# Fourteen adaLN items of an encoder layer computed on VectorE

### What does this kernel compute?

```python
mod = (silu(c) @ w_ada + b_ada).reshape(bsz, 9, 1024)
x = sandwich(x, swiglu(w_gate1, w_up1, w_down1), mod[:, 0], mod[:, 1], mod[:, 2], 0.5)
x = sandwich(x, hybrid_mixer,                    mod[:, 3], mod[:, 4], mod[:, 5], 1.0)
x = sandwich(x, swiglu(w_gate2, w_up2, w_down2), mod[:, 6], mod[:, 7], mod[:, 8], 0.5)

def sandwich(x, y_fn, shift, scale, gate, weight):
    h = rms_norm(x, g_pre) * (1.0 + scale) + shift
    y = rms_norm(y_fn(h), g_post)
    return x + weight * gate * y
```

### Which lines change?

The four items of the first sub-layer's shift and scale stay on TensorE; the fourteen others leave it. Their weights are stored transposed on the host, so that a partition holds one output's 1024 weights, four outputs of it per item. At the start the silu vector is spread to a row of 1024 on all partitions (`SCB`, in a buffer that is used only later) by eight matmuls with a broadcast left operand and two copies on ScalarE. An item is then four `tensor_tensor_reduce` on VectorE, 128 x 1024 each, a product with a sum along the row, and one add of the bias. In the gate and up phase the items stand at units 16 to 27, two products to a unit. In the down projection an item's first half stands before the post-norm of the tile before, and its second half behind that post-norm, between the square and the scaling of the next pre-norm. `make_gg` is split into `gg_col` on VectorE and a later `gg_row`; the four table operations and the last gate row move into the mixer's projections.

```diff
-    wada_d = din("w_ada", [18, 128, 8, 512]).ap()
+    wada_d = din("w_ada", [4, 128, 8, 512]).ap()
+    wadat_d = din("w_adat", [14, 128, 4096]).ap()
...
+        S.op('dve', lambda e: e.tensor_copy(out=SCW, in_=SC[:].unsqueeze(2).broadcast_to([128, 8, 128])),
+             reads=[("sc",)], writes=[("scw",)])
+        for b in range(2):
+            def fn(e, b=b):
+                ins = None
+                for k in range(4):
+                    ins = e.matmul(PS[6 + b][:, k * 128:(k + 1) * 128], lhsT=SCW[:, 4 * b + k, :], rhs=IDENTB[:],
+                                   start=True, stop=True)
+                return ins
+            S.op('pe', fn, reads=[("scw",), ("identb",)], writes=[ps_key(6 + b)])
+            S.op('act', lambda e, b=b: e.copy(out=SCB[:, b * 512:(b + 1) * 512], in_=PS[6 + b][:]),
+                 reads=[ps_key(6 + b)], writes=[("scb",)])
...
-    def ada_item(i, hh):
+    def ada_dot(i, hh, cc):
         idx = plans[0][("ada", i, hh)]
-        ada_mm(rbuf(ring_slot[idx]), ring_keys(idx), i, hh)
-        ring_release(idx)
+        w = rbuf(ring_slot[idx]).rearrange("p k c -> p (k c)")[:, cc * 1024:(cc + 1) * 1024]
+        c0 = i * 8 + hh * 4 + cc
+        S.op('dve', lambda e: e.tensor_tensor_reduce(
+            out=w, in0=w, in1=SCB, scale=1.0, scalar=0.0, op0=ALU.mult, op1=ALU.add, accum_out=ADOT[:, c0:c0 + 1]),
+            reads=ring_keys(idx) + [("scb",)], writes=ring_keys(idx) + [("adot", c0)])
+        if cc == 3:
+            cs = slice(i * 8 + hh * 4, i * 8 + hh * 4 + 4)
+            S.op('dve', lambda e: e.tensor_tensor(out=MODT[:, cs], in0=ADOT[:, cs], in1=COLA[:, cs], op=ALU.add),
+                 reads=[("adot", c0 - q) for q in range(4)] + [("cola",)], writes=[("modt", i, hh)])
+            ring_release(idx)
+
+    def ada_dots(i, hh, half):
+        for cc in (2 * half, 2 * half + 1):
+            ada_dot(i, hh, cc)
...
-        for n, i in enumerate((15, 16, 19, 20, 24, 25)):
-            a.setdefault(i, []).append(lambda n=n: ada_item(2 + n // 2, n % 2))
-        a[17] = [gates]
-        a[26] = [lambda: make_gmod(1)]
+        for n, i in enumerate((16, 18, 20, 22, 24, 26)):
+            for half in range(2):
+                a.setdefault(i + half, []).append(lambda n=n, half=half: ada_dots(2 + n // 2, n % 2, half))
+        a[19].append(lambda: gg_col(0, 0.5))
+        a[21].append(gates)
+        a[27].append(lambda: make_gmod(1))
...
-            ada_item(5 + t // 2, t % 2)
-            if t == 1:
-                make_gg(1, 1.0)
-            if t == 5:
+            for n, half in {0: ((0, 0), (0, 1), (1, 0)), 7: ()}.get(t, ((t + 1, 0),)):
+                ada_dots(5 + n // 2, n % 2, half)
+            if t == 2:
+                gg_row(1, 7)
+            if t == 6:
                 make_gmod(2)
-            if t == 7:
-                make_gg(2, 0.5)
-            if 3 <= t < 7:
-                table_op(t - 3)
 
         def after(t):
             if t < TPH - 1:
-                front(X[:, t, :], [("X", t)], t % 2)
+                c3 = front_square(X[:, t, :], [("X", t)])
+            if hf == 0 and t < 7:
+                ada_dots(5 + (t + 1) // 2, (t + 1) % 2, 1)
+                if t == 0:
+                    gg_col(1, 1.0)
+                if t == 6:
+                    gg_col(2, 0.5)
+            if t < TPH - 1:
+                front_scale(X[:, t, :], [("X", t)], t % 2, c3)
```

More of the change, by code:

```diff
@@ L215, in build_nc @@
     MODT = COLA[:, 0:72]
+    ADOT = sb("ADOT", [128, 72], F32)
     GMOD = sb("GMOD", [128, 3, 8], F32)
@@ L234, in build_nc @@
     GT = YB[0:8, 0:256].bitcast(F32)
+    SCB = KBP[:, 0:2, :].rearrange("p a b -> p (a b)")
+    SCW = KBP[:, 2:4, :].rearrange("p a (b m) -> p (a b) m", m=128)
     JNK = SG[:].bitcast(BF16)[:, 0, :]
@@ L334, in ada @@
         def ada(i, hh, slot=None):
-            add(("ada", i, hh), full(wada_d[2 * i + hh]), slot)
+            n = 2 * i + hh - 4
+            add(("ada", i, hh), lambda slot: (rbuf(slot).rearrange("p k c -> p (k c)"), wadat_d[n]), slot)
         for g in range(11):
@@ L455, in make_gmod, with gg_col @@
              reads=[("modt", 3 * s + 1, 0), ("modt", 3 * s + 1, 1), ("colb",)], writes=[("gmod", s)])
-    def make_gg(s, wgt):
+    def gg_col(s, wgt):
         gi = 3 * s + 2
@@ L461, in make_gg, with gg_row @@
              reads=[("modt", gi, 0), ("modt", gi, 1), ("colb",)], writes=[("gc",)])
-        S.op('pe', lambda e: e.transpose(out=PS[7][0:8, 0:128], in_=GC[:], identity=IDENT[:]),
-             reads=[("gc",), ("ident",)], writes=[ps_key(7)])
-        S.op('dve', lambda e: e.tensor_copy(out=GT, in_=PS[7][0:8, 0:128]), reads=[ps_key(7)], writes=[("yb", 0)])
+    def gg_row(s, bank):
+        S.op('pe', lambda e: e.transpose(out=PS[bank][0:8, 0:128], in_=GC[:], identity=IDENT[:]),
+             reads=[("gc",), ("ident",)], writes=[ps_key(bank)])
+        S.op('dve', lambda e: e.tensor_copy(out=GT, in_=PS[bank][0:8, 0:128]), reads=[ps_key(bank)], writes=[("yb", 0)])
         dma_sp(ggd[s], GT, [("ggd", s)], reads=[("yb", 0)], ch=("ggd", s))
@@ L770, in mixer @@
                     back(1, 7, 1, 4)
+                if hf == 0 and tag == ("win", 1) and g == 0:
+                    gg_row(2, 5)
+                if hf == 0 and n in (1, 3, 5, 7):
+                    table_op(n // 2)
                 proj_T(tag, g, dst3, g, b0 + g, name, 0, (2, 3, 1, 0)[n % 4])
@@ L1169, in save_kv @@
                 (VBP[:], VB[:, 4:8, :], [("VB", t) for t in range(4, 8)] + [("vbones",)]))):
-            dma_sp(dst, src, [("kvp", i)], reads=keys, ch=("kv", i), regions=("R2",))
+            dma_sp(dst, src, [("kvp", i)] + {1: [("scb",), ("scw",)]}.get(i, []), reads=keys, ch=("kv", i),
+                   regions=("R2",))
     wd_late = {7: [8], 8: [9], 9: [10]}
@@ L1179, in gates @@
         def gates():
-            make_gg(0, 0.5)
+            gg_row(0, 7)
             load_gg(0)
@@ L1289, in build_nc @@
     es.close()
+    mybir.codegen_inst_isa_subclasses(nc)
     return nc
@@ L1321, in down @@
         return np.ascontiguousarray(f(inp[a])[0].reshape(11, 2, 128, 1024).transpose(0, 2, 1, 3))
+    w_ada = f(inp["w_ada"])[0]
+    w_adat = np.ascontiguousarray(w_ada[:, 2048:].reshape(D, 14, 4, 128).transpose(1, 3, 2, 0)).reshape(14, 128, 4096)
     shared = {
-        "w_ada": cols(f(inp["w_ada"])[0], 512), "b_ada": f(inp["b_ada"])[0].reshape(72, 128),
+        "w_ada": cols(w_ada[:, 0:2048], 512), "w_adat": w_adat, "b_ada": f(inp["b_ada"])[0].reshape(72, 128),
         "g_pre": np.ascontiguousarray(g_pre), "g_post": np.ascontiguousarray(g_post),
```

### Where does the old version spend its time?

The page is one execution under the profiler, slowest core; times in us unless marked ns, Lnnn a source line. Parts: engine busy times, 40 slices in busy tenths (PEclk is TensorE's granted clock), DMA queues, the critical chain, the costliest instruction groups (busy, mean ns, idle before and its releaser), DMA issues.

```text
span 1337.5 us, 21760 instructions; the slowest of 8 cores (1332.2 to 1337.5 us)
## 1 busy us (share of the span) xinstructions
PE 1272.5 (95%) x7941; PEld 606.3 (45%) x7941; DVE 456.9 (34%) x835; ACT 445.2 (33%) x902; POOL 188.0 (14%) x394
## 2 busy tenths in 40 slices
PE   2699999999999999999999999999999999999997
PEld 1344444554454444444444444444445444444443
DVE  2132112453463455212442212244135455512132
ACT  2241111333666552211432111143366654311111
POOL 3011101221121112101320001011011111200000
PEclk9999999999999999999999999999999999999999
DMA  9998977748236339983448674401613234999111
GB/s 176 172 202 152 171 120 122 137 84 150 41 57 134 73 66 167 173 158 131 149 152 167 113 126 85 78 1 34 109 27 66 53 67 93 164 165 160 32 48 63
DMA packets 32096, 148.25 MB, mean 111 GB/s; under 512 B 3274, under 2 KB 8567, under 8 KB 20344
## 3 DMA queue, kind: packets, MB, share of 16 engines
q0 software_dynamic: 26128, 129.64, 54.6%
q1 hardware_dynamic: 5864, 17.22, 3.8%
HBM read 258.36 MB, written 8.40 MB: 199 GB/s over the span
## 4 chain that ended last, share of the span: by engine, by line
PE 91%; DMA 4%; ACT 1%; issue 1%; DVE 1%; POOL 0%; DVEq 0%; ACTq 0%; another core or an unknown queue 0%; POOLq 0%
PE psall L677 21%; PE psall L636 17%; PE psall L639 17%; PE psall L786 10%; PE psall L712 6%; PE psall L988 4%; PE psall L885 3%; DMA RING<-w_gu 3%; PE psall L726 2%; PE psall L923 2%; PE psall L895 2%; PE psall L667 1%; DMA R<-w_ada 1%; PE psall L525 1%; PE psall L437 1%
## 5 line engine op out<-in xcount | busy, mean ns | idle before, releaser
L677 PE MATMUL psall<-R 128*128 128x512 bf16 x1320 | 288.6, 379 | 0.0
L636 PE MATMUL psall<-HT,RING 128*128 128x512 bf16 x928 | 220.9, 381 | 7.2 <-DMA RING<-w_gu 5.3
L646 DVE TENSOR_TENSOR R<-SG,psall 128x512 bf16<-128x512 f32 x136 | 93.5, 687 | 383.2 <-ACT SG L644 356.9
L639 PE MATMUL psall<-HT,RING 128*128 128x512 bf16 x928 | 219.9, 380 | 0.0
L644 ACT ACTIVATE SG<-psall 128x512 f32<-128x512 f32 x136 | 81.2, 597 | 376.6 <-PE psall L639 376.5
L677 PEld LDWEIGHTS psall<-R 128*128 128x128 bf16 x1320 | 128.3, 98 | 151.3
L786 PE MATMUL psall<-HT,RING 128*128 128x512 bf16 x640 | 146.9, 379 | 1.0 <-ACT HT L509 0.9
L636 PEld LDWEIGHTS psall<-HT,RING 128*128 128x128 bf16 x928 | 90.5, 98 | 116.5 <-issue 9.8
L639 PEld LDWEIGHTS psall<-HT,RING 128*128 128x128 bf16 x928 | 91.1, 98 | 110.3 <-issue 1.4
L901 ACT ACTIVATE R<-psall 128x512 bf16<-128x512 f32 x202 | 107.1, 599 | 44.1 <-PE psall L895 30.6
L561 ACT ACTIVATE SG<-psall 128x1024 bf16<-128x1024 f32 x32 | 32.8, 1024 | 188.6 <-PE psall L677 188.6
(11 more groups left out here) (131 smaller groups left out, 1051.5 us busy)
## 6 DMA issues: line engine op xcount, KB each, us to landing
RING<-w_gu POOLq DMA_DIRECT2D x53, 1024.0 KB, 9.9
R<-w_down POOLq DMA_DIRECT2D x44, 512.0 KB, 16.8
R<-w_ada POOLq DMA_DIRECT2D x10, 1024.0 KB, 20.5
RING<-w_in POOLq DMA_DIRECT2D x10, 1024.0 KB, 9.9
RING<-w_ada POOLq DMA_DIRECT2D x8, 1024.0 KB, 10.0
out<-X SPq DMA_DIRECT2D x16, 512.0 KB, 2.6
R<-w_gu POOLq DMA_DIRECT2D x5, 1024.0 KB, 54.9
X<-x POOLq DMA_DIRECT2D x8, 512.0 KB, 27.6
```

Of the source, the lines that this page charges most:

```text
L636: e.matmul(PS[bG][:], lhsT=rb[:, k, jj * 128:(jj + 1) * 128], rhs=HT[:, k, tb * 512:(tb + 1) * 512], start=(k == 0), stop=(k == 7))
L639: ins = e.matmul(PS[bU][:], lhsT=rb[:, k, 256 + jj * 128:256 + (jj + 1) * 128], rhs=HT[:, k, tb * 512:(tb + 1) * 512], start=(k == 0), sto ...
L646: S.op('dve', (lambda e, bU=bU, sgi=sgi, j=j, tb=tb: e.tensor_tensor(out=AT[:, tb, j, :], in0=SG[:, sgi, :], in1=PS[bU][:], op=ALU.mult)), ...
L677: ins = e.matmul(PS[bk][:], lhsT=AT[:, t // 4, j, (t % 4) * 128:(t % 4 + 1) * 128], rhs=WD[:, j, hh * 512:(hh + 1) * 512], start=(j == 0), ...
```

### How fast was the old version?

| | us |
|---|---|
| time, median of 3 runs (lowest to highest) | 1338.79 (1337.23 to 1339.17) |
| the profiled execution's own time | 1339.02 |
| its span on the slowest core | 1337.5 |
| TensorE matmuls (PE) busy | 1272.5 (95%) |
| TensorE weight loads (PEld) busy | 606.3 (45%) |
| VectorE (DVE) busy | 456.9 (34%) |
| ScalarE (ACT) busy | 445.2 (33%) |
| GpSimd (POOL) busy | 188.0 (14%) |
| chain that ended last: PE, DMA, the rest | 91%, 4%, 5% |

### What happened to the run time?

About level: a run takes 0.42% less time than it did.

The changed kernel takes 1333.4 us (median; the lowest 1332.06 us) against 1338.98 us before in the same series. The ratio is 0.9958 with a 95% interval of 0.9948 to 0.9968: faster by 5.6 us, a third of the forecast gain and outside the range, whose lower and upper ends were 1314 and 1332 us.

What follows compares the result with a forecast made beforehand. TensorE was taken to bound the first gate and up phase and the down projection. Items, waits and clock, 11.2 + 4.6 + 1.5 = 17.3 us, would mostly be saved, giving 1321 us, range 1314 to 1332 us.

Steps and rivals of the forecast that it cites:

- in gate and up two units leave room for four products: Gate and up phase: VectorE has room in two units for 4 products with a sum.
- most of 17.3 us is saved: TensorE, gate and up and down projection: 11.2 us of items, 4.6 us of waits and 1.5 us of lowered clock mostly go.
- The price of a product: VectorE: a 128x1024 bf16 product with a sum costs about a two-operand pass, 1.23 us, so an item some 5 us.
- The strongest case for a slower kernel: VectorE: a product takes 2 us, 12.4 us per tile against 10.7, setting both phases' pace; about 1348 us; slower had 0.10.
- The gain of the items on TensorE: Gate and up and down projection: fourteen items of 0.80 us leave TensorE, 11.2 us, with 4.6 us of waits they cause.
- two waits of 0.69 us: Down projection: TensorE's 0.69 us wait for the gate column and one more like it go.
- 1.78 and 1.40 us of waits: Gate and up phase: TensorE's waits for the gate column, 1.78 us, and a late slice of w_ada, 1.40 us, go.
- some 1.5 us of clock: Gate and up phase, after the 1.40 us pause: some 1 to 2 us of lowered TensorE clock go, summed as 1.5.
- the wait for a late slice: Gate and up phase: TensorE's 1.40 us wait for a late slice of w_ada goes.
- The fit in the down projection: Down projection: VectorE has 9.4 us of work in a tile of about 9.8 us; fits narrowly, banks give a tile of slack.

### Why was the prediction wrong?

- **The outcome and its main cause.** The kernel became 5.6 us faster (1338.98 to 1333.4 us), where 17.8 us were forecast (1338.79 to 1321 us). The missing time is mostly a pause of TensorE, 3.4 to 6.8 us in sum on each core, in the first gate and up phase, with a granted clock of 0.86 in the 25 us around its end on the slowest core; together they cost 7.6 us. The cause is the load queue, not VectorE's work. The six items there share two slots. A slot is now released by VectorE's fourth product, which stands two or three units later, instead of by TensorE's matmuls, and the queue, which the program works off in order, stood empty for 11 us. The fifth item went out at 135.0 instead of 125.2 us and landed at 150.7 instead of 141.9 us. VectorE waited 8.43 us for it at the head of its queue, with the products behind it that free TensorE's banks.
- **What shows it.** With a third slot, the same products at the same units, the kernel took 1327.27 us, and TensorE no longer waited for VectorE in that phase. With the fifth and sixth item's products two units later, and the loads as late as in the changed kernel, it took 1325.23 us, and the phase ended 7.6 us earlier than in the changed kernel (mean of the cores). With all six items ahead of a gate and up weight in the queue it took 1328.62 us. With these six items put back on TensorE it took 1333.87 us, no slower than the whole change.
- **The step that failed** is the sentence that in gate and up two units leave room for four products, with the conclusion that most of 17.3 us is saved; 9.5 us of that sum belong to the gate and up phase, and 0.4 us came. It weighed VectorE's work against the time of a unit, and that sum was right: with a third slot the same work fits and delays nothing. It never asked when the slots of the weights come free. It counted the waits in that phase as time that goes, and put at nothing the waits that VectorE would take over for the same weights: 12.5 us on the slowest core, 8.43 us of it for the fifth item, at which the slowest core of the kernel before had not waited at all. VectorE came to that item at 142.4 us, TensorE had taken it at 142.56 us; only the load was later.
- **The price of a product was right.** Forecast from a two-operand pass of 1.23 us, it measured 1.22 us and an accumulator read of 0.08 us. The strongest case for a slower kernel, a product of 2 us, did not happen. Its time of 1348 us was not added up either: eight tiles of 12.4 instead of 10.7 us alone would give about 1352 us.
- **The gain of the items on TensorE was right in kind.** 0.80 us for each of eight items and two waits of 0.69 us make 7.8 us in the down projection; it became 6.7 us shorter (87.44 to 80.76 us, means over the cores). In the gate and up phase 4.8 us of items, 1.78 and 1.40 us of waits and some 1.5 us of clock make 9.5 us. With the last two items later the time to the down projection became 8.0 us shorter (213.35 to 205.37 us), so most of that gain was there to be had. The rest is mostly a matter of the core: the wait for a late slice, forecast at 1.40 us from the slowest core, stood on three of the eight cores only (1.0 to 1.4 us), and the granted clock from 150 to 175 us was 0.95 on the slowest core and 1.00 on the seven others. The items and the 1.78 us alone make 6.6 us, and counted from unit 14 the phase became 7.4 us shorter.
- **The fit in the down projection was a little too optimistic.** It was put at 9.4 us of VectorE's work in a tile of about 9.8 us. In the last four tiles a tile took 10.29 us, against about 10.0 us where VectorE did not hold it up. VectorE's work in such a tile adds up to 9.7 us, and waiting is part of its cycle too: the scaling stood 0.62 us for a GpSimd value that the products themselves had slowed. No run takes that wait away.
- **The mixer was left out.** From there on the changed kernel takes 0.8 us longer in the mean of the cores, and TensorE waits 0.8 to 1.0 us on each core for VectorE, which is still at the last tile's post-norm when the mixer begins; the kernel before has no such wait. So in the means the forecast 17.3 us went as follows: 6.3 us were gained, 7.6 us lost to the pause and its clock, 1.5 us to the gate and up terms, 1.1 us to the tiles and 0.8 us to the mixer.
- **What stays open.** In the four further kernels the part from the mixer on took 1.1 to 1.6 us longer than before. The wait of 0.8 to 1.0 us is in all of them; no run separates the rest from the spread of the cores, which is over 1 us. The four table operations and a gate row that moved there were not tried apart.

### What carries over to other kernels?

When work moves from one engine to another, ask what its end releases, and not only whether the new engine has time: a later release of a shared slot shifts every load behind it in an in-order queue. Compare the DMA row of the page in that stretch: here a gap of zeros followed by a full queue marked the load that was asked for too late. A wait that moves to the head of another engine's queue holds up everything behind it there, so put work that may wait for a load where the engine's next results are not needed for a while, or give the load one more buffer.

### What did the runs show of the hardware?

The product with a sum runs as two instructions on VectorE, the main one of 1.22 us and an accumulator read of 0.08 us, from one such pair to the next 1.37 us (150.82 to 152.19 us).

GpSimd slows down beside it. Its 128x1 operation in the pre-norm took 0.22 us in the kernel before; in the changed kernel it took 1.19 us in each tile where VectorE's product ran at the same time, and in the down projection 1000 ns in the mean against 232 ns. The kernel before, timeline:

```profile
242.47 0.22 POOL L484 TENSOR_SCALAR ST<-ST 128x1 f32<-128x1 f32 x1 [3.16 <-ACT SG L495]
```

The Trainium skill says in "SBUF — State Buffer", section "Who interferes with whom", that a VectorE instruction with two inputs in SBUF contends with a GpSimd instruction that reads SBUF. The trace agrees: both inputs of this product lie in SBUF, and the GpSimd operation beside it took 1.19 us instead of 0.22 us. The next GpSimd operation began when the product was over (261.74 us) and took 0.57 us, as before.

TensorE's clock fell behind the pause: after 5.98 us of idling six matmuls took 2.76 us where eight take 1.89 us, and the granted clock was 0.50 from 154.2 to 157.5 us, half of full speed, and 1.00 again from 160 to 175 us. With the pause cut to 0.43 us the clock stayed at 1.00.
